# PEER key search: from the expert stream to the query stage of a hybrid decoder step

## The chip, the core and the metric

The kernel runs on one core of one Trainium2 chip. Its engines are TensorE (PE; its weight loads PEld), VectorE (DVE), ScalarE (ACT), GpSimd (POOL) and SyncE (SP), which here only starts transfers; transfers run on 16 DMA engines. The metric is the device time of one execution in microseconds. Lower is better.

## The reference

One step of a one-layer decoder on 1024 prompt rows and 32 sample rows (8 sequences of 4) of width 1024, in float32: a combined projection, sliding-window attention beside an RWKV-7 recurrence, gates, an output projection, and then the PEER layer, which the change touches. For each row and each of 8 heads two halves of a query are scored against 128 keys each; the best 16 of each half are paired, the best 16 of the 256 pairs name 16 of 16384 experts, and two rows of 1024 numbers are fetched for each:

```python
s = jnp.einsum("thcd,hcnd->thcn", q, sub_keys)
sv, si = lax.top_k(s, PEER_TOPK)
cand_s = sv[:, :, 0, :, None] + sv[:, :, 1, None, :]
cand_i = si[:, :, 0, :, None] * N_KEYS + si[:, :, 1, None, :]
best_s, best_pos = lax.top_k(cand_s, PEER_TOPK)
idx = jnp.take_along_axis(cand_i, best_pos, axis=-1)
gate = jax.nn.softmax(best_s, axis=-1)
act = jax.nn.gelu(jnp.einsum("thkd,td->thk", expert_u[idx], xt))
return jnp.einsum("thk,thkd->td", gate * act, expert_v[idx])
```

(The reshapes of the candidates to 256 columns are left out.)

## The kernel before

**Two streams in one program.** The *front* does everything up to the query scores, in five blocks of 1, 2, 2, 2 and 1 tiles of 128 rows; the last block also has the 32 sample rows. Each block goes through the stages norm, proj, att (datt), el, ch (dec), out, merge, op and qy, with a fence at the end of most phases at which all five engines meet (`fenced`, L568-572). The *expert stream* works on 66 units. A unit is one head of one tile (64 of them; unit u is head u % 8 of tile u // 8), or four heads of the sample rows folded onto 128 partitions (2). It has 8 slots, and a slot handles two of the 16 experts. GpSimd gathers one expert for each of 128 rows (8 KB a row) into one of 10 ring buffers (L2099). VectorE takes the dot product with the row (L2225), ScalarE makes a weight of it (L2285-2291), and then the value row is accumulated either by TensorE (L2338, with a diagonal made on ScalarE at L2303) or by VectorE (L2124); `owner` (L219) says which, by a fixed mix per stage. A ring buffer is free for the next gather after its accumulation.

**The order is fixed when the program is built.** `interleave` (L162) merges both streams on each engine: the front yields positions, the experts yield slots, and a table (`pace`, L125-141) says which position belongs to which slot. The table comes from assumed shares of each stage (L118) and from `FETCHED` (L122). Each engine works through its own list in order, so an instruction that waits holds up both streams on that engine.

**Ranking.** For each unit five steps find its 16 experts (L2133-2206): `keys_first` and `keys_second` find the best sixteen of each half (MAX8, FIND_INDEX8, MATCH_REPLACE8, then MAX8 and FIND_INDEX8 on what is left) and add all pairs; `pairs` finds the best sixteen of 256; `ids_first` and `ids_second` turn positions into expert numbers. `rankings` (L179) gives each step a slot of its own, as early as it may: not in el or ch, not more than a few units ahead, and not before the front has passed the unit's scores by 26 positions. A due slot, from 9 slots ahead of the unit's first on, ends the search for a better one.

**How scores reach it.** In the query stage TensorE makes one of 16 half-heads at a time, 5 positions apart (L1153-1168): 8 accumulating matmuls per half-head into bank 0 or 1, a copy to SBUF on ScalarE (L1506), and one score matmul per tile (L1149) into bank 2 or 3. ScalarE copies the scores to SBUF (L1495; L1498 for the sample rows), SyncE stores 128 KB per tile and head to HBM (L763, L765) and, at a slot that `scores_due` (L200) gives, loads the unit's 128 KB again (L2025) into one of two buffers, after waiting for the store and for the buffer (L2019-2024). In the same queue SyncE loads weights through four buffers of 512 KB (L613, 16 of them per query stage), stores rows, and loads the next block's input columns (L620). The query stage's fence waits for the last stores. `L570` in the rows is the wait at a fence.

Of the kernel before, what the change touches and what calls it, by code (L numbers as in the profile page):

```python
# [13 lines left out]
P = 128  # L14
# [156 lines left out]
STEPS = 5  # L171


def scored(u):
    q = block_of(u // PH)
    return START[q]["qy"] + 10 * (u % PH if u < TILES * PH else HU * (u - TILES * PH + 1) - 1)
# [21 lines left out]


def scores_due(u):  # L200
    slot = max(RANKED[u - 2][0] + 1.5, RANKED[u][0] - 2.0)
    while reached(slot) < scored(u) + 12 and slot < RANKED[u][0] - 0.25:
        slot += 0.25
    return slot
# [61 lines left out]
class Program:  # L266
# [30 lines left out]
    def build(self):  # L297
# [4 lines left out]
        self.s_d = dr("score_rows", [NU, P, 2 * NKEY])  # L302
# [28 lines left out]
    def signals(self):  # L331
# [58 lines left out]
        self.s_out = self.sems("s_out0", "s_out1")  # L390
        self.hrow_in, self.x2_in, self.found, self.keys_used, self.idx_by = self.sems(
            "hrow_in", "x2_in", "found", "keys_used", "idx_by")
        self.exp_by, self.gate_by, self.si_by, self.sif_by, self.dots_by = self.sems(
            "exp_by", "gate_by", "si_by", "sif_by", "dots_by")
# [6 lines left out]
        self.sc_in = self.sems("sc_in0", "sc_in1")  # L401
        self.uv_in = self.sems(*[f"uv_in{n}" for n in range(RING)])

    def buffers(self, c):
# [36 lines left out]
        self.cleft = self.sm[:].rearrange("p a k -> p (a k)")  # L441
# [113 lines left out]
        with ExitStack() as a:  # L555
# [9 lines left out]
            self.sst = s1("score_out", P, 2, 2, 2, NKEY)  # L565
            self.sqj = self.sst[:].rearrange("p a t z k -> p (a t z k)")[:, 0:D]
# [48 lines left out]
    def stages_sp(self, e):  # L615
# [19 lines left out]
        for q in range(NBK):  # L635
# [114 lines left out]
            for h in range(PH):  # L750
                if h == 3 and not last(q):
                    yield S["qy"] + 40
                    e.wait_ge(self.q_h, ends_tile(q))
                    e.wait_ge(self.q_turned, 2 * ends_tile(q))
                    for tl in range(tiles):
                        e.wait_ge(self.rows_out[tl], 32 * stored_rows(tl, q))
                    x_columns(q + 1)
                yield S["qy"] + 10 * h + 11
                e.wait_ge(self.s_by, NHALF * q + 2 * h + 2)
                for tl in range(tiles):  # L760
                    src = self.sst[:, h % 2, tl, :, :].rearrange("p a k -> p (a k)")
                    if tl < BLOCK_TILES[q]:
                        e.dma_start(self.s_d[(FIRST_TILE[q] + tl) * PH + h], src).then_inc(self.s_out[h % 2], 16)  # L763
                    else:
                        e.dma_start(self.s_d[TILES * PH + h // HU][(h % HU) * TS:(h % HU + 1) * TS, :], src[0:TS, :]  # L765
                                    ).then_inc(self.s_out[h % 2], 16)
# [7 lines left out]
    def stored(self, q, h):  # L774
        return 4 * FIRST_TILE[q] + (h // 2 + 1) * pieces_of(q)
# [3 lines left out]
    def front_pe(self, e):  # L779
# [4 lines left out]
        for q in range(NBK):  # L784
# [358 lines left out]
            def score(hc):  # L1143
                e.wait_ge(self.y_by, NHALF * q + hc + 1)
                if hc >= 2:
                    e.wait_ge(self.s_by, NHALF * q + hc - 1)
                for tl in range(tiles):
                    n = size(tl)
                    z = mm(fb[0:n, 2 + hc % 2, tl * P:(tl + 1) * P], self.qTq[:, hc % 2, tl * P:tl * P + n],  # L1149
                           self.sk[:, hc, :], start=True, stop=True)  # L1150
# [109 lines left out]
    def front_act(self, e):  # L1260
# [5 lines left out]
        for q in range(NBK):  # L1266
# [202 lines left out]
            for tl in range(tiles):  # L1469
# [5 lines left out]
                e.activation(self.sqj[0:n, :], self.xr[0:n, tl, :], ACT.Square, accum_out=self.qcol[0:n, tl, 0:1]  # L1475
# [12 lines left out]
            def score(hc):  # L1488
                h, z = divmod(hc, 2)
                e.wait_ge(self.s_done, NHALF * q + hc + 1)  # L1490
                if z == 0:
                    if h >= 2:
                        e.wait_ge(self.s_out[h % 2], 16 * self.stored(q, h - 2))
                nt = BLOCK_TILES[q]
                n = e.copy(self.sst[:, h % 2, 0:nt, z, :],  # L1495
                           fb[:, 2 + hc % 2, 0:nt * P].rearrange("p (t k) -> p t k", t=nt))
                if last(q):
                    n = e.copy(self.sst[0:TS, h % 2, nt, z, :], fb[0:TS, 2 + hc % 2, nt * P:(nt + 1) * P])  # L1498
                n.then_inc(self.s_by, 1)

            for hc in range(NHALF):
# [5 lines left out]
                if hc:  # L1507
# [971 lines left out]
```

## Time and profile before

| | us |
|---|---|
| median of 3 runs | 3877.06 |
| lowest and highest | 3874.15, 3884.37 |
| the profiled execution, its own time | 3876.08 |
| its span | 3874.3 |

The profile's page gives busy times, a timeline in slices, the chain of waits, and groups of instructions by line. Times are from the span's start. Windows show how busy each engine was in a stretch, the granted TensorE clock as a share of full speed, the mean busy share of the DMA engines (it can read a little over 1) and what they moved. A wait is named by the waiting instruction, the one it waited for, the total, the count and the longest.

### The profile page before, as it was taken

The numbers are of one execution on the slowest core, as the hardware profiler recorded it, in microseconds if no ns is written. First come the engines' busy times: TensorE is split into PE (matmuls) and PEld (weight loads), VectorE is DVE, ScalarE is ACT, GpSimd is POOL, SyncE is SP. The second block draws the span as 40 slices with busy tenths as digits, with TensorE's granted clock in tenths as the row PEclk, the third lists the DMA queues.
The fourth block names the chain that finished last, engine by engine and source line by source line (L and its number), as shares of the span: only waits on it lengthen the run. The fifth ranks groups of instructions, "written<-read, shape, count | busy, mean of one in ns | idle before, by whom it ended". The sixth has DMA issues, their size and how long they took to land.

```text
span 3874.3 us, 51091 instructions
## 1 busy us (share of the span) xinstructions
PE 2974.2 (77%) x17733; PEld 1917.9 (50%) x17733; DVE 2766.3 (71%) x5576; ACT 1440.4 (37%) x3923; POOL 1354.7 (35%) x1218
## 2 busy tenths in 40 slices
PE   6867668977887897859778897767677877766666
PEld 5846456665534564537336574544244644432221
DVE  2324878567988788668878796778677785786676
ACT  3212433234464354324353452233443353333232
POOL 0011242132345432323354433334355432434442
PEclk8878779988889998979789998888888789989888
DMA  4377757899998999989889999999889799999998
GB/s 159 120 270 294 279 203 274 312 382 366 408 379 337 385 416 417 410 354 420 355 336 407 417 422 399 418 370 384 335 307 414 309 378 401 411 420 421 412 421 331
DMA packets 262995, 1380.68 MB, mean 356 GB/s; under 512 B 33913, under 2 KB 70521, under 8 KB 126402
## 3 DMA queue, kind: packets, MB, share of 16 engines
q0 software_dynamic: 152064, 1107.36, 70.4%
q1 hardware_dynamic: 110674, 270.07, 18.7%
q8 instruction: 140, 2.29, 0.2%
q14 instruction: 117, 0.96, 0.1%
HBM read 1345.64 MB, written 32.70 MB: 356 GB/s over the span
## 4 chain that ended last, share of the span: by engine, by line
PE 32%; DMA 29%; DVE 11%; issue 7%; ACT 3%; POOL 3%; SPq 2%; DVEq 0%; POOLq 0%; ACTq 0%
DMA ring<-in_uv_dram,expert_id 21%; PE acc L2338 11%; PE front L1107 5%; DMA weights_in<-in_w_all_dram 5%; PE front L815 4%; PE front L964 3%; DVE ring L2225 3%; PE front L1162 2%; DVE y_dve L2124 2%; PE front L1125 2%; POOL ring L2099 2%; DMA score_rows<-score_out 1%; PE front L796 1%; DMA s_unit<-score_rows 1%; DMA h_tile<-in_final_g_dram 1%
## 5 line engine op out<-in xcount | busy, mean ns | idle before, releaser
L2099 POOL DMA_INDIRECT ring<-in_uv_dram,expert_id x1056 | 1232.4, 1167 | 2358.5 <-PE acc L2338 1226.5
L2225 DVE CUSTOM_DVE_ANT_0 ring<-ring,h_tile 128x1024 f32<-128x1024 f32 x1056 | 1279.6, 1228 | 359.1 <-DMA ring<-in_uv_dram,expert_id 323.8
L2338 PE MATMUL acc<-ring,diag 128*128 128x512 f32 (+1 forms) x2472 | 1302.3, 668 | 296.3 <-ACT diag L2303 213.7
L2338 PEld LDWEIGHTS acc<-ring,diag 128*128 128x128 f32 (+1 forms) x2472 | 486.1, 208 | 897.5 <-issue 492.7
L2124 DVE SCALAR_TENSOR_TENSOR y_dve<-ring,weights,y_dve 128x1024 f32<-128x1024 f32 x429 | 550.5, 1283 | 43.3 <-ACT weights L2291 27.1
L2285 ACT ACTIVATE acts<-dots 128x2 f32<-128x2 f32 x528 | 107.2, 203 | 991.4 <-DVE dots L2225 981.5
L815 PE MATMUL front<-hT,weights_in 128*128 128x257 f32 (+6 forms) x1600 | 311.2, 352 | 36.0 <-DVE hT L1574 25.6
L1162 PE MATMUL front<-h2T,weights_in 128*128 128x256 f32 (+2 forms) x1280 | 266.5, 367 | 62.5 <-DMA weights_in<-in_w_all_dram 61.1
L815 PEld LDWEIGHTS front<-hT,weights_in 128*128 128x128 f32 (+2 forms) x1600 | 268.0, 192 | 91.8 <-DVE hT L1574 28.7
L1162 PEld LDWEIGHTS front<-h2T,weights_in 128*128 128x128 f32 x1280 | 232.3, 210 | 115.2 <-issue 92.3
L2303 ACT ACTIVATE diag<-ident,weights 128x128 f32<-128x128 f32 x593 | 221.4, 391 | 117.2 <-PE acc L2338 87.2
L2291 ACT ACTIVATE weights<-acts,gate 128x1 f32<-128x1 f32 x1056 | 254.1, 288 | 17.2
L1107 PE MATMUL front<-hT_again,weights_in 128*128 128x256 f32 (+2 forms) x1280 | 242.9, 347 | 9.6 <-DMA weights_in<-in_w_all_dram 7.6
L1107 PEld LDWEIGHTS front<-hT_again,weights_in 128*128 128x128 f32 x1280 | 214.1, 193 | 42.3 <-issue 16.3
L2285 ACT ACT_TABLE_LOAD x141 | 180.9, 1283 | 6.9 <-DVE dots L2225 4.4
L1125 PE MATMUL front<-weights_in,big 128*128 128x512 f32 (+1 forms) x288 | 145.7, 662 | 43.2 <-DMA weights_in<-in_w_all_dram 23.2
L1125 PEld LDWEIGHTS front<-weights_in,big 128*128 128x128 f32 (+1 forms) x288 | 56.4, 202 | 131.5 <-issue 81.1
L1289 ACT ACTIVATE praw<-front,bias 128x257 f32<-128x257 f32 (+5 forms) x70 | 30.5, 436 | 178.8 <-PE front L815 178.7
L1814 DVE TENSOR_TENSOR gated<-sig,front 128x256 f32<-128x256 f32 (+2 forms) x80 | 29.1, 372 | 83.3 <-PE front L1107 82.0
L2225 DVE DVE_READ_ACCUMULATOR2_ANT dots<- 128x1 f32 x1056 | 87.1, 82 | 0.0
L857 PE MATMUL front<-kT,qT 64*128 64x128 f32 x128 | 38.1, 394 | 63.6 <-DVE sc L1627 36.8
L2138 DVE MAX8 top_s<-s_unit 128x8 f32<-128x128 f32 x132 | 31.8, 282 | 72.6 <-DMA s_unit<-score_rows 72.3
(333 smaller groups left out, 3544.6 us busy)
## 6 DMA issues: line engine op xcount, KB each, us to landing
weights_in<-in_w_all_dram SPq DMA_DIRECT2D x340, 512.0 KB, 8.8
ring<-in_uv_dram,expert_id POOLq DMA_INDIRECT x1056, 11.9
s_unit<-score_rows SPq DMA_DIRECT2D x66, 128.0 KB, 10.2
score_rows<-score_out SPq DMA_DIRECT2D x64, 128.0 KB, 10.1
sub_keys<-in_sub_keys_dram SPq DMA_DIRECT2D x5, 1024.0 KB, 18.1
h_tile<-in_final_g_dram SPq DMA_DIRECT2D x9, 512.0 KB
x_rows<-in_x_dram SPq DMA_DIRECT2D x8, 512.0 KB, 11.2
x_rows<-x_rows SPq DMA_DIRECT2D x8, 512.0 KB, 7.7
```

Source lines behind the costliest of these rows:

```text
L815: z = mm(fb[0:rows, m % 4, lo:1 + N], w[:, k, 0:rows], self.hT[:, k, lo:1 + N], start=(k == 0), stop=(k == KT - 1))
L964: z = mm(out[h, half[k]], lhsT[h, half[k]], rhs[h, half[k]], start=start, stop=stop)
L1107: z = mm(fb[:, s % FB, 0:N], w[:, at + k, :], of[:, k, 0:N], start=(k == 0), stop=(k == count - 1))
L1125: z = mm(fb[0:n, 2 * tl + d, :], merged[:, k, tl * P:tl * P + n], w[:, d * 512:(d + 1) * 512], start=(k == 0), stop=(k == KT - 1))
L1162: z = mm(fb[:, hc % 2, 0:N], w[:, k, :], self.h2T[:, k, 0:N], start=(k == 0), stop=(k == KT - 1))
L2099: e.indirect_dma_start(out=self.ring[:, kk % RING, :], out_offset=None, in_=self.i["uv"], in_offset=bass.IndirectOffsetOnAxis(ap=self.idx[ ...
L2124: e.scalar_tensor_tensor(out=self.ya[:], in0=v, scalar=w, in1=self.ya[:], op0=ALU.mult, op1=ALU.add).then_inc(self.dve_acc, 1)
L2225: n = e.tensor_tensor_reduce(part, part, self.hrow[:, m % 2, :], 1.0, 0.0, ALU.mult, ALU.add, self.dot[:, z, k:k + 1])
L2285: ch(e.activation(self.act[:, z, ks], self.dot[:, z, ks], ACT.Gelu))
L2291: e.mul(self.wt[:, z, k:k + 1], self.act[:, z, k:k + 1], self.gate[:, z, k:k + 1]).then_inc(self.wt_by, 1)
L2303: e.mul(self.diag[:, (n - 1) % 4, 0:w], places[:], self.wt[:, z, k:k + 1]).then_inc(self.diag_by, 1)
L2338: z = e.matmul(self.acc[0:n, d, :], self.diag[:, (at - 1) % 4, 0:n], self.ring[:, kk % RING, D + d * 512:D + (d + 1) * 512], start=first, ...
```

## The change

VectorE searches both halves' scores in the query stage, straight from PSUM, per head for all tiles of the block. Values and positions of 16 units stay in SBUF. The score buffer in HBM, its stores and loads, ScalarE's score copies and their semaphores go. The scores use four PSUM banks (two in the last block, where the sample rows take the others), and TensorE waits until VectorE has read those that it will overwrite. Ranking has three steps left, from one slot later on; a step may be placed when the front has passed the search by 3 positions. The pair addition moves into `pairs`. ScalarE's cast of the positions (`ids_cast`) waits for the search and for the unit before; its square of the rows goes to another buffer. `SHARES`, `FETCHED` and `MIXES` stay.

```diff
-STEPS = 5
+STEPS = 3
+TOPS = 2 * PH
...
+def keyed_at(u):
+    q, h = scored(u)
+    return START[q]["qy"] + 10 * h + 13
...
-            due = SLOTS * u - 9 + n
+            due = SLOTS * u - 8 + n
             while slot < due and (stage_at(slot) in ("el", "ch") or u >= slot // SLOTS + AHEAD - 1
-                                  or reached(slot) < scored(u) + 26):
+                                  or reached(slot) < keyed_at(u) + 3):
                 slot += 1
...
-        self.sc = sb("s_unit", P, 2, 2, NKEY)
-        self.sm = sb("s_left", P, 2, NKEY)
-        self.sv = sb("top_s", P, 2, TOPK)
-        self.si = sb("top_i", P, 2, TOPK, dt=U32)
+        self.sv = sb("top_s", P, TOPS, 2, TOPK)
+        self.si = sb("top_i", P, TOPS, 2, TOPK, dt=U32)
...
-                yield S["qy"] + 10 * h + 11
-                e.wait_ge(self.s_by, NHALF * q + 2 * h + 2)
                 for tl in range(tiles):
-                    src = self.sst[:, h % 2, tl, :, :].rearrange("p a k -> p (a k)")
-                    if tl < BLOCK_TILES[q]:
-                        e.dma_start(self.s_d[(FIRST_TILE[q] + tl) * PH + h], src).then_inc(self.s_out[h % 2], 16)
...
-            for h in range(2):
-                e.wait_ge(self.s_out[h], 16 * self.stored(q, PH - 2 + h))
             yield from self.fenced(e, q, "oq", S["qy"] + 82)
...
+    def score_bank(self, q, hc):
+        return 2 + hc % 2 if last(q) else 2 + hc % 4
...
             def score(hc):
+                h, held = hc // 2, 1 if last(q) else 2
                 e.wait_ge(self.y_by, NHALF * q + hc + 1)
-                if hc >= 2:
-                    e.wait_ge(self.s_by, NHALF * q + hc - 1)
+                if h >= held:
+                    e.wait_ge(self.s_by, PH * q + h - held + 1)
...
-            def score(hc):
-                h, z = divmod(hc, 2)
-                e.wait_ge(self.s_done, NHALF * q + hc + 1)
...
-                n = e.copy(self.sst[:, h % 2, 0:nt, z, :],
-                           fb[:, 2 + hc % 2, 0:nt * P].rearrange("p (t k) -> p t k", t=nt))
...
             e.wait_ge(self.q_h, FIRST_TILE[q] + tiles)
+            for h in range(PH):
+                units = [((FIRST_TILE[q] + tl) * PH + h, self.score_bank(q, 2 * h), tl * P) for tl in range(BLOCK_TILES[q])]
+                if last(q) and h % HU == HU - 1:
+                    units.append((TILES * PH + h // HU, 4, 0))
+                each = [(n % 2, u % TOPS, z, fb[:, bank + z, at:at + NKEY]) for n, (u, bank, at) in enumerate(units)
+                        for z in range(2)]
+                yield S["qy"] + 10 * h + 12
+                e.wait_ge(self.s_done, NHALF * q + 2 * h + 2)
+                for u, _, _ in units:
+                    if u >= TOPS:
+                        e.wait_ge(self.keys_used, u - TOPS + 1)
+                        e.wait_ge(self.sif_by, u - TOPS + 1)
+                for n, y, z, keys in each:
+                    ch(e.max(out=self.sv[:, y, z, 0:8], in_=keys))
+                ch.settle()
+                yield S["qy"] + 10 * h + 12.3
+                for n, y, z, keys in each:
+                    ch(e.max_index(out=self.si[:, y, z, 0:8], in_max=self.sv[:, y, z, 0:8], in_values=keys))
+                    ch(e.match_replace(out=self.kleft[:, n, z, :], in_to_replace=self.sv[:, y, z, 0:8], in_values=keys,
+                                       imm_value=-3.0e38))
+                ch.settle()
+                e.sem_inc(self.s_by, 1)
+                yield S["qy"] + 10 * h + 12.6
+                for n, y, z, keys in each:
+                    ch(e.max(out=self.sv[:, y, z, 8:16], in_=self.kleft[:, n, z, :]))
+                ch.settle()
+                yield S["qy"] + 10 * h + 12.9
+                for n, y, z, keys in each:
+                    ch(e.max_index(out=self.si[:, y, z, 8:16], in_max=self.sv[:, y, z, 8:16],
+                                   in_values=self.kleft[:, n, z, :]))
+                ch.settle()
+                e.sem_inc(self.keyed, 1)
             yield from self.fenced(e, q, "oq", S["qy"] + 82)
...
     def experts_sp(self, e):
-        rows, scores = self.rows_sp(e), self.scores_sp(e)
...
+        yield from self.rows_sp(e)
...
+        def pairs(u):
+            q, h = scored(u)
+            sv = self.sv[:, u % TOPS, :, :]
+            ch.settle()
+            e.wait_ge(self.keyed, PH * q + h + 1)
...
-        steps = (keys_first, keys_second, pairs, ids_first, ids_second)
+        steps = (pairs, ids_first, ids_second)
...
         def ids_cast(u):
-            e.wait_ge(self.si_by, u + 1)
-            e.copy(self.sif[:], self.si[:]).then_inc(self.sif_by, 1)
+            q, h = scored(u)
+            e.wait_ge(self.keyed, PH * q + h + 1)
+            if u:
+                e.wait_ge(self.idx_by, u)
+            e.copy(self.sif[:], self.si[:, u % TOPS, :, :]).then_inc(self.sif_by, 1)
```

## Rows read from the trace of the kernel before

**Rows 1.** The page's first line.

```profile
span 3874.3 us, 51091 instructions
```

**Rows 2.** Windows: length; busy PE, PEld, DVE, ACT, POOL (instructions); clock; DMA share; GB/s.

```profile
325.00:784.00 459.00, 357.35 (x3137) 273.69 (x3138) 337.05 (x609) 174.44 (x395) 114.28 (x100) 0.84 0.73 272
...
916.00:1040.00 124.00, 116.41 (x429) 80.92 (x428) 99.86 (x237) 50.68 (x142) 43.38 (x38) 0.97 0.97 392
...
1040.00:1148.00 108.00, 90.75 (x236) 43.67 (x236) 92.48 (x233) 61.18 (x176) 41.32 (x37) 0.82 0.94 370
...
1854.00:1975.00 121.00, 92.23 (x238) 45.68 (x239) 101.39 (x251) 57.53 (x181) 45.11 (x37) 0.78 0.90 361
...
2206.00:2333.00 127.00, 111.78 (x443) 84.54 (x442) 119.16 (x262) 63.89 (x131) 45.66 (x38) 0.94 1.02 421
...
3456.00:3874.00 418.00, 273.68 (x496) 93.01 (x496) 291.56 (x569) 127.30 (x421) 166.61 (x150) 0.88 0.97 398
```

**Rows 3.** Windows: query stages of blocks 1 to 4, VectorE's entry to fence.

```profile
787.70:900.50 112.80, 82.96 (x360) 64.05 (x358) 75.41 (x162) 34.38 (x109) 33.32 (x29) 0.89 0.98 392
1580.30:1719.70 139.40, 95.54 (x379) 68.85 (x377) 86.09 (x178) 35.24 (x120) 43.90 (x37) 0.87 0.96 392
2400.10:2551.70 151.60, 106.00 (x375) 71.94 (x374) 105.39 (x221) 40.56 (x139) 50.07 (x43) 0.85 1.01 417
3317.80:3455.40 137.60, 100.55 (x389) 62.24 (x388) 111.00 (x240) 41.67 (x162) 52.89 (x48) 0.89 1.02 421
```

**Rows 4.** DMA queues from 842 to 856 us, and the page's DMA issues.

```profile
q0 software_dynamic: 709, 5.15, 88.2%
q1 hardware_dynamic: 711, 0.68, 14.1%
...
s_unit<-score_rows SPq DMA_DIRECT2D x66, 128.0 KB, 10.2
score_rows<-score_out SPq DMA_DIRECT2D x64, 128.0 KB, 10.1
```

**Rows 5.** Timeline of VectorE, unit 0: start, us, line, operation, [idle before].

```profile
247.11 0.49 DVE L2138 MAX8 top_s<-s_unit 128x8 f32<-128x128 f32 x2 [19.00 <-DMA s_unit<-score_rows]
...
249.50 0.49 DVE L2154 MAX8 top_s<-s_left 128x8 f32<-128x128 f32 x2 [0.62 <-DVE s_left L2145]
...
250.47 0.29 DVE L2158 FIND_INDEX8 top_i<-top_s,s_left 128x8 uint32<-128x128 f32 x1
...
250.91 0.42 DVE L2161 TENSOR_TENSOR cand<-top_s 128x256 f32<-128x256 f32 x1
...
256.63 0.17 DVE L2201 SCALAR_TENSOR_TENSOR expert_id<-pick 128x16 uint32<-128x16 f32 x1
```

**Rows 6.** Windows of line L2138 alone: query stages of blocks 1 and 4.

```profile
787.70:900.50 112.80, 1.44 (x6) 0.89 0.98 392
...
3317.80:3455.40 137.60, 1.92 (x8) 0.89 1.02 421
```

**Rows 7.** VectorE's groups by shape: busy us, mean ns.

```profile
L2161 DVE TENSOR_TENSOR cand<-top_s 128x256 f32<-128x256 f32 x66 | 28.1, 426 | 10.4 <-DVE top_i L2158 1.0
...
L1814 DVE TENSOR_TENSOR gated<-sig,front 128x256 f32<-128x256 f32 x48 | 19.5, 417 | 28.4 <-PE front L1107 27.1 <-DVE s_left L2145 0.5 <-ACT sig L1463 0.2
```

**Rows 8.** Timeline of ScalarE in the first query stage.

```profile
238.90 0.27 ACT L1495 COPY score_out<-front 128x128 f32<-128x128 f32 x1
...
258.87 0.27 ACT L1495 COPY score_out<-front 128x128 f32<-128x128 f32 x1
...
312.77 0.27 ACT L1495 COPY score_out<-front 128x128 f32<-128x128 f32 x1
...
324.14 1.06 ACT L1274 ACTIVATE sq<-hT 128x1028 f32<-128x1028 f32 x1 [11.10 <-SPq L570]
```

**Rows 9.** Waits of the whole span: us in total, times, longest.

```profile
DVE top_s L2138 <- DMA s_unit<-score_rows: 72.3, 6, 19.1
...
ACT score_out L1495 <- DMA score_rows<-score_out: 37.6, 4, 15.8
```

More of the change, by code:

```diff
@@ L197 @@
 RANKED = rankings()
[L200 to L204, printed above, removed]
 def late(s):
@@ L389, in signals @@
         self.rows_out = self.sems("rows_out0", "rows_out1", "rows_out2")
[L390 to L394, printed above, removed]
+        self.hrow_in, self.x2_in, self.found, self.keyed, self.keys_used, self.idx_by = self.sems(
+            "hrow_in", "x2_in", "found", "keyed", "keys_used", "idx_by")
+        self.exp_by, self.gate_by, self.sif_by, self.dots_by = self.sems(
+            "exp_by", "gate_by", "sif_by", "dots_by")
         self.xa, self.wt_by, self.diag_by, self.pe_acc, self.dve_acc = self.sems(
@@ L749, in stages_sp @@
                 e.dma_start(self.h2_d[row:row + n, :], self.h[0:n, tl % 2, :]).then_inc(self.rows_out[tl], 16)
[L750 to L757, printed above, removed]
-                yield S["qy"] + 10 * h + 11
-                e.wait_ge(self.s_by, NHALF * q + 2 * h + 2)
-                for tl in range(tiles):
-                    src = self.sst[:, h % 2, tl, :, :].rearrange("p a k -> p (a k)")
-                    if tl < BLOCK_TILES[q]:
-                        e.dma_start(self.s_d[(FIRST_TILE[q] + tl) * PH + h], src).then_inc(self.s_out[h % 2], 16)
-                    else:
-                        e.dma_start(self.s_d[TILES * PH + h // HU][(h % HU) * TS:(h % HU + 1) * TS, :], src[0:TS, :]
-                                    ).then_inc(self.s_out[h % 2], 16)
+            if not last(q):
+                yield S["qy"] + 40
+                e.wait_ge(self.q_h, ends_tile(q))
+                e.wait_ge(self.q_turned, 2 * ends_tile(q))
+                for tl in range(tiles):
+                    e.wait_ge(self.rows_out[tl], 32 * stored_rows(tl, q))
+                x_columns(q + 1)
             yield S["qy"] + 81.5
@@ L1506, in front_act @@
                 e.copy(self.qTq[:, hc % 2, 0:N], fb[:, hc % 2, 0:N]).then_inc(self.y_by, 1)
-                if hc:
-                    yield S["qy"] + 5 * hc + 2.5
-                    score(hc - 1)
-            yield S["qy"] + 80.5
-            score(NHALF - 1)
-            e.wait_ge(self.s_by, NHALF * (q + 1))
+            e.wait_ge(self.y_by, NHALF * (q + 1))
             yield from self.fenced(e, q, "oq", S["qy"] + 82)
@@ L2003, in experts_sp @@
     def experts_sp(self, e):
-        rows, scores = self.rows_sp(e), self.scores_sp(e)
-        a, b = next(rows, None), next(scores, None)
-        while a is not None or b is not None:
-            if b is None or (a is not None and a <= b):
-                yield a
-                a = next(rows, None)
-            else:
-                yield b
-                b = next(scores, None)
-    def scores_sp(self, e):
-        def score_rows(u):
-            if u < TILES * PH:
-                q, h = block_of(u // PH), u % PH
-                e.wait_ge(self.s_out[h % 2], 16 * self.stored(q, h))
-            else:
-                for z in range(2):
-                    e.wait_ge(self.s_out[z], 16 * self.stored(NBK - 1, HU * (u - TILES * PH) + 2 + z))
-            if u >= 2:
-                e.wait_ge(self.keys_used, u - 1)
-            e.dma_start(self.sc[:, u % 2, :, :].rearrange("p a k -> p (a k)"), self.s_d[u]
-                        ).then_inc(self.sc_in[u % 2], 16)
-        yield 0.0
-        score_rows(0)
-        yield 0.7
-        score_rows(1)
-        for u in range(2, NU):
-            yield scores_due(u)
-            score_rows(u)
+        yield from self.rows_sp(e)
     def rows_sp(self, e):
@@ L2163, in keys_second @@
                                sv[:, 1, :].unsqueeze(1).to_broadcast([P, TOPK, TOPK]), ALU.add))
-        def pairs(u):
             ch.settle()
+            e.sem_inc(self.keys_used, 1)
             if u:
```

58 lines of the change are left out of this document (10 added, 48 removed).

## The prediction

> **What bounds the kernel now.** I read four views in this order: busy time by stage, the waits, the DMA queues, and the timeline of the first unit. The span is 3874.3 us [rows 1]. In the windows by stage, block 1 (from 325 us on) moves 272 GB/s at a DMA share of 0.73: the fetch is not its limit. From block 2 on the stages between the query stages sit at 361 to 421 GB/s, share 0.90 to 1.02, and the tail at 0.97 [rows 2]. 1.02 is the most that any stage shows, so from there on the gathered expert rows set the pace, VectorE close behind: 119.16 of 127 us busy in the merge of block 3 [rows 2]. The four late query stages, each taken from VectorE's entry to the fence that ends it, are at 0.96 to 1.02 too, but there VectorE is busy only 67 to 81% [rows 3]. That idle time is what the change wants to fill, so it decides the case.
>
> Why do query stages hold up the front as well? In 14 us of block 1's query stage the gather queue got 709 packets through and SyncE's queue 711 [rows 4]: one for one, so a small packet of SyncE's queue costs the turn of an 8 KB one. A score transfer is 128 KB [rows 4], 128 packets of 1 KB by the code, and the weights wait behind it in the same queue.
>
> **The change, part by part.** The terms are summed against the profiled execution (3876.08 us, 1 us under the median of 3877.06), whose span is 1.8 us shorter.
>
> *Key search into the query stage.* The first unit shows the price: from the first MAX8 at 247.11 to the last FIND_INDEX8 at 250.76, less an idle 0.62, 3.0 us [rows 5]. The instructions are the same before and after, only their source is now PSUM. A query stage of two tiles gets 16 units, 48 us; the last one (8 units and 2 of the decode rows) 30 us; the first 24 us. What leaves these stages is the key search that already ran there: 3, 3, 4 and 4 units (L2138 appears 6 times in the first of them and 8 in the last, two per unit), 9, 9, 12 and 12 us [rows 6].
>
> *Ranking is packed closer.* The planner places one step per slot, as early as its rules allow, and allows none in the stages el and ch. By its table of positions the late query stages hold 15, 18, 22 and 23 slots. With five steps per unit that is about 3 to 4.5 units, with three steps 5 to 7.5. Following its rules I get 2, 2.5, 2.5 and 3 more units ranked inside them. What is left of a unit (pairs and ids) takes 250.91 to 256.80, 5.9 us [rows 5]: 12, 15, 15 and 18 us more. The diff leaves the owners of the accumulations alone, so VectorE keeps half of these too.
>
> *Sum on VectorE.* Block 1: 75.4 + 48 - 9 + 12 = 126 us of work in a stage that took 112.8. Block 2: 86.1 + 48 - 9 + 15 = 140 in 139.4. Block 3: 105.4 + 48 - 12 + 15 = 156 in 151.6. Block 4: 111.0 + 30 - 12 + 18 = 147 in 137.6 [rows 3]. VectorE becomes the bound of all four. Its best stage is 94% busy, with semaphore gaps inside its chains [rows 2]; my 3.0 and 5.9 us contain such gaps, so I divide by 0.97: 130, 144, 161 and 151.5 us, or 17 + 5 + 9 + 14 = **45 us lost**. Divided by 1 it is 28, by 0.88 it is 105: these are the ends. What is queued behind the key search on VectorE is the expert stream: dot products, so ScalarE's weights, so TensorE's accumulations, so the ring slots that the gathers wait for. TensorE may run two heads ahead of VectorE (one in block 4), so its scores should rarely wait; I take that at nothing, covered by that lead, and up to 3 us a head in block 4 (24 us) if the lead is gone.
>
> *The PSUM source.* VectorE's 128x256 TENSOR_TENSOR took 417 ns with one operand in PSUM (L1814) and 426 ns with both in SBUF (L2161) [rows 7]. So I take no surcharge; no row shows MAX8 on PSUM, so the bounds are -9 ns an instruction and, as a guess to the other side, a quarter of its 280 ns. The Trainium skill says otherwise ("VectorE: DVE Perf Modes", the section on the TRN2 errata): a fixed 58 cycles from SBUF and 120 from PSUM, and its rules for kernel authors advise a copy to SBUF where many operations follow. By its 62 cycles at 0.96 GHz the sum would be an estimated 23 us worse.
>
> *First query stage.* ScalarE copied the second half of unit 0's scores at 238.90, and VectorE began on them only when they had come back from HBM, at 247.11; ScalarE, and with it TensorE's front, stood behind that until 258.9 [rows 5, 8]. Direct reads give 8 us. At the stage's end the last score copy began at 312.77, but SyncE released the fence at 324.1, after the last store had landed [rows 8]; VectorE's last unit takes 3 us in its place, another 8 us. In between, eight stores and two loads less ahead of the weights: 4 us. Together **20 us gained**; DMA and experts don't bound this stage, so the front carries it on. The bounds are 8 and 30.
>
> *DMA removed elsewhere.* 66 loads and 64 larger stores of 128 KB go, plus 8 small ones [rows 4]. At 418 GB/s one is 0.31 us of the engines' time. The stores lie in the query stages, where VectorE now sets the pace, and give nothing there. Of the loads some 50 lie elsewhere: 16 us, of which three quarters in saturated stages, **12 us**. Bounds: 0 and 16.
>
> *VectorE relieved outside.* Some 45 units' key search, 135 us, leaves the other stages and the tail. Where the DMA share is 1.02 this gives nothing: the rows just wait in the ring. In attention of blocks 2 and 3 (0.94 and 0.90) and the projection of block 2 (0.97) [rows 2] it can lift the share towards 1.02: 8.5 + 14 + 6 = 28 us at most, nothing at least. The softmax chain holds the share down as well, so I take 18. Block 1 gives 5 of the 16 us of key search that leave it, the tail 3: **26 us**.
>
> *Waits that go.* VectorE's 72.3 us for scores and ScalarE's 37.6 us for stores [rows 9] lie in stages costed above; what is late next there is VectorE itself. The fence now waits for VectorE instead of a store; that is in the sum. ScalarE's copies and SyncE's issues cost nothing, since neither engine ends those stages. The new waits on used buffers point 16 units back and are met long before.
>
> Sum: +45 - 20 - 12 - 26 = -13 us, **3863 us**.
>
> **Rivals.**
> *1. VectorE's work fits under the gathers* (for it: its 19 to 33% idle time; against it: 126 to 156 us of work in 113 to 152 us). Then the stages fall to what the engines must move, share times length over 1.02 less some 20 removed transfers: 101, 124, 143 and 133 us, 41 us gained. With the 58 us of the other terms: 3777 us. Chance 0.14.
> *2. Query stages stretched: slower.* Each head is now a block of 6 us on VectorE (two units) with no dot product between; the ring holds 10 rows, TensorE and ScalarE hold some of them, and when the block ends the gathers have run dry, so VectorE meets an empty ring. At 88% it loses 105 us and, with the outside relief halved, gains 45: 3936 us. It decides from about 95% down, where loss and gain are equal. For it: in block 1 VectorE was 67% busy with the gathers saturated, so it does wait for rows; against it: 94% in the merge [rows 2, 3]. Chance 0.22.
> *3. Even*: the outside relief is hidden, since DMA or the front's chain holds those stages; 45 lost, 20 + 12 + 5 gained: 3884 us. Chance 0.15.
> *4. PSUM reads cost a quarter more*: 58 units with 6 such reads, 348 times 70 ns, 24 us in the stages where VectorE binds: 3887 us. This is what the Trainium skill's rule, in the section named above, would make of it. The rows speak against it: chance 0.04.
>
> **How the numbers follow.** The forecast has the remaining 0.45; its own range is 3835 to 3905 (the division by 1 or by 0.93, the relief between 8 and 36). Three runs span 10 us, so 0.3% (12 us) is about what a measurement tells from no change. The forecast falls to faster by over 0.3% in 58% of its cases, to no change in 28%, to slower in 14%; rival 1 is faster; rival 2 slower; rivals 3 and 4 are split about evenly between no change and slower. Faster 0.40, same 0.23, slower 0.37. A range with at most 2 in 10 outside reaches towards both far rivals without holding them whole: 3795 to 3930.
>
> **What would show it.** In the windows, late query stages of 130, 144, 161 and 151 us with VectorE over 90% busy and the DMA share down to 0.85 to 0.9; MAX8 on PSUM at about 280 ns; the first gather near 250 us and block 1's norm near 305; attention at a share near 1. The prediction is wrong if VectorE stays under 85% in those stages while they get longer (rival 2, and the ring's waits show it), if they get shorter (rival 1), if the first three instructions take over 330 ns (rival 4), or if the stages between them don't move (rival 3).

## The result and the profile after

The changed kernel takes 3895.22 us (median of 8 runs, 3887.94 to 3907.0) against 3879.2 us for 8 runs of the kernel before: a ratio of 1.0043 (95% interval 1.0032 to 1.0054), slower by 0.43%. The forecast was 3863 us, faster by 0.4%; the time lies in its range, on the other side of no change. The profiled execution of after took 3895.93 us, so the two traces stand 19.8 us apart in their spans, against 16 us between the medians.

The page of after, first line, and busy times:

```profile
span 3894.1 us, 50643 instructions
...
PE 2983.9 (77%) x17733; PEld 1920.0 (49%) x17733; DVE 2763.7 (71%) x5576; ACT 1422.5 (37%) x3834; POOL 1349.9 (35%) x1218
```

VectorE has no more to do than before (2766.3 us busy there): the search is the same instructions. So the question is only where it does them. The windows of the late query stages, VectorE's entry to the fence as in [rows 3]; columns as in [rows 2]:

```profile
774.50:906.30 131.80, 90.99 (x364) 67.23 (x362) 119.26 (x409) 32.44 (x100) 34.15 (x30) 0.88 0.86 329
1581.80:1726.90 145.10, 95.24 (x356) 65.64 (x354) 129.76 (x428) 35.67 (x116) 38.69 (x35) 0.85 0.90 360
2409.40:2574.40 165.00, 108.50 (x368) 71.73 (x366) 149.46 (x465) 42.34 (x137) 46.12 (x43) 0.85 0.92 364
3325.50:3484.30 158.80, 105.66 (x397) 63.55 (x396) 142.45 (x385) 46.18 (x147) 54.81 (x48) 0.86 0.97 387
sum 600.70, PE 400.38 PEld 268.15 DVE 540.93 ACT 156.64 POOL 173.78; mean PE 100.10 PEld 67.04 DVE 135.23 ACT 39.16 POOL 43.44
```

Read three columns against [rows 3]. The lengths went from 541.4 us in all to 600.7: 59 us lost. VectorE's busy share went from 67 to 81% to 89 to 91%, in every stage nearly the same. The DMA share went the other way, from 0.96 to 1.02 down to 0.86 to 0.97: the bound has changed hands. The waits inside block 1's query stage show it from GpSimd's side. After, then before:

```profile
POOL ring L2066 <- DVE y_dve L2091: 58.5, 11, 13.2
ACT acts L2231 <- DVE dots L2168: 56.8, 9, 10.0
...
POOL ring L2066 <- PE acc L2284: 14.4, 6, 3.3
```

```profile
POOL ring L2099 <- PE acc L2338: 45.0, 9, 20.9
...
POOL ring L2099 <- DVE y_dve L2124: 14.7, 3, 5.5
ACT acts L2285 <- DVE dots L2225: 10.8, 6, 4.2
```

The gathers now wait for VectorE's accumulations (58.5 us instead of 14.7), and ScalarE waits for its dot products (56.8 instead of 10.8). One head's search in the timeline of VectorE, block 1:

```profile
785.94 0.89 DVE L1820 MAX8 top_s<-front 128x8 f32<-128x128 f32 x4 [5.37 <-PE front L1133]
786.87 0.09 DVE L1824 MATCH_VALUE_LOAD top_i<-top_s,front 128x8 f32 x1
...
791.47 1.23 DVE L2168 CUSTOM_DVE_ANT_0 ring<-ring,h_tile 128x1024 f32<-128x1024 f32 x1 [0.19 <-DVE top_i L1835]
```

Four maxima in a row, then the rest; 5.5 us pass until the next dot product, for two units. The first query stage and its end, in the timelines of GpSimd and ScalarE:

```profile
248.21 1.17 POOL L2066 DMA_INDIRECT ring<-in_uv_dram,expert_id  x1 [140.64 <-DVEq L2147]
...
306.34 2.01 ACT L1257 ACTIVATE sq<-hT 128x1028 f32<-128x1028 f32 x2 [7.09 <-DVEq L562]
```

The first gather leaves at 248.21, and block 1's norm starts at 306.34 instead of 324.14 [rows 8]: 17.8 us gained. The attention stages of blocks 2 and 3 and the merge of block 3:

```profile
1047.00:1159.00 112.00, 89.45 (x236) 44.96 (x236) 78.71 (x155) 61.41 (x175) 39.95 (x36) 0.82 0.92 369
1866.00:1987.00 121.00, 91.26 (x236) 46.78 (x236) 80.68 (x158) 61.47 (x178) 44.74 (x37) 0.79 0.90 360
2218.00:2340.00 122.00, 110.08 (x443) 83.78 (x442) 109.69 (x204) 67.06 (x138) 45.93 (x38) 0.96 1.02 421
```

In attention VectorE has 14 and 21 us less to do than in [rows 2], and the DMA share is where it was, 0.92 and 0.90 against 0.94 and 0.90. Block 3's attention takes 121 us in both kernels, block 2's 112 us against 108. The merge of block 3 is 5 us shorter (122 against 127) at the same 421 GB/s, so some 2 MB less were moved there; the loads that are gone would fit that. Last, VectorE's groups by shape on the new source (`front` is PSUM, `keys_left` SBUF):

```profile
L1824 DVE FIND_INDEX8 top_i<-top_s,front 128x8 uint32<-128x128 f32 x132 | 38.3, 290 | 0.0
...
L1835 DVE FIND_INDEX8 top_i<-top_s,keys_left 128x8 uint32<-128x128 f32 x132 | 35.4, 285 | 0.0
L1820 DVE MAX8 top_s<-front 128x8 f32<-128x128 f32 x132 | 29.9, 285 | 30.4 <-PE front L1133 28.9 <-DVE expert_id L2144 1.4
L1831 DVE MAX8 top_s<-keys_left 128x8 f32<-128x128 f32 x132 | 29.5, 281 | 5.0 <-DVE keys_left L1825 0.5
```

So reading the scores from PSUM costs these instructions 4 to 5 ns each.

### The profile page after: what moved, and what is told of

It is laid out like the page before. It is cut to its first block, busy times and chain, and to the rows that moved or that the text cites. A ratio compares the mean times of both kernels' runs of the same rounds, so it can differ in the third digit from the quotient of the medians.

```text
span 3894.1 us, 50643 instructions
## 1 busy us (share of the span) xinstructions
PE 2983.9 (77%) x17733; PEld 1920.0 (49%) x17733; DVE 2763.7 (71%) x5576; ACT 1422.5 (37%) x3834; POOL 1349.9 (35%) x1218
## 4 chain that ended last, share of the span: by engine, by line
PE 27%; DMA 23%; DVE 21%; issue 8%; ACT 3%; POOL 3%; SPq 1%; DVEq 0%; POOLq 0%; ACTq 0%
DMA ring<-in_uv_dram,expert_id 19%; PE acc L2284 9%; DVE ring L2168 6%; PE front L795 4%; PE front L1087 4%; DVE y_dve L2091 4%; DMA weights_in<-in_w_all_dram 4%; PE front L944 3%; PE front L1105 2%; POOL ring L2066 2%; DVE top_i L1835 1%; DVE top_i L1824 1%; DVE keys_left L1825 1%; PE front L776 1%; SPq L715 1%
## 5 line engine op out<-in xcount | busy, mean ns | idle before, releaser
L2284 PE MATMUL acc<-ring,diag 128*128 128x512 f32 (+1 forms) x2472 | 1315.8, 675 | 332.3 <-ACT diag L2249 249.5
L1145 PE MATMUL front<-h2T,weights_in 128*128 128x256 f32 (+2 forms) x1280 | 257.4, 358 | 14.4 <-DMA weights_in<-in_w_all_dram 13.1
L1133 PE MATMUL front<-sub_keys,queryT 128*128 128x128 f32 (+1 forms) x288 | 52.8, 299 | 48.2 <-DVEq L1828 29.3
```

The costliest lines, as they stand in the source:

```text
L1145: z = mm(fb[:, hc % 2, 0:N], w[:, k, :], self.h2T[:, k, 0:N], start=(k == 0), stop=(k == KT - 1))
L2284: z = e.matmul(self.acc[0:n, d, :], self.diag[:, (at - 1) % 4, 0:n], self.ring[:, kk % RING, D + d * 512:D + (d + 1) * 512], start=first, ...
```

## The experiments

Two theories were set against each other. **W:** VectorE's total work became the bound of the late query stages, and what it was relieved of elsewhere had been hidden. **R:** the order of the work did it, that is, head blocks without a dot product and a stop at the fence, so that the gathers ran out of free slots. In the table, "late stages" is the sum of the four windows in the run's own profile; the ratio is to the kernel before, run beside it. Beside the three groups of experiments the kernel before had medians of 3883.9, 3879.7 and 3881.4 us, so where a gain by the medians and one by the ratios differ, the ratios are the better guide.

| run | median, us | ratio (95% interval) | late stages, us |
|---|---|---|---|
| before | 3879.2 | 1 | 541.4 |
| after | 3895.22 | 1.0043 (1.0032 to 1.0054) | 600.7 |
| e1: ranking out of the query stages | 3828.73 | 0.9857 (0.9836 to 0.9877) | 523.1 |
| e2: the same in before | 3893.49 | 1.0019 (1.0001 to 1.0036) | 535.0 |
| e3: after, no key search | 3808.5 | 0.9798 (0.9777 to 0.9819) | 502.2 |
| e4: before, no key search | 3872.48 | 0.9969 (0.9957 to 0.998) | 543.1 |
| e5: fence waits later | 3893.8 | 1.0035 (1.0024 to 1.0046) | 598.8 |
| e6: more accumulations on TensorE | 3860.18 | 0.9941 (0.9924 to 0.9957) | 564.0 |
| e7: loads put back | 3910.47 | 1.0074 (1.0057 to 1.0091) | 602.3 |
| e8: search spread out | 3888.6 | 1.0021 (1.0009 to 1.0033) | 596.9 |
| e9: e1 and e5 | 3831.5 | 0.9862 (0.9838 to 0.9885) | 520.8 |
| e10: e1 and e6 | 3820.68 | 0.9843 (0.982 to 0.9865) | 515.2 |
| e11: e1, e5 and e8 | 3829.54 | 0.9861 (0.9838 to 0.9884) | 524.9 |

**e1: the ranking out of the late query stages.**

```diff
-            while slot < due and (stage_at(slot) in ("el", "ch") or u >= slot // SLOTS + AHEAD - 1
+            while slot < due and (stage_at(slot) in ("el", "ch") or stage_at(slot) == "qy" and u >= PH or u >= slot // SLOTS + AHEAD - 1
```

> The changed kernel, with the ranking (pairs and ids) barred from the query stages of blocks 1 to 4 as it already is from el and ch: by the planner's table 11, 13, 15 and 15 of its steps go to the projection and attention stages after them, some 22, 26, 30 and 30 us of VectorE's work, 107 us in all. Theory W (the late query stages grew by 59 us because VectorE's total work in them became the bound, at 90% busy): they shrink to what the DMA engines must move, 111, 128, 149 and 151 us by share times length over 1.02, 40 to 60 us less in all, and the projections, where VectorE is now 73% busy, give back at most 15: 3835 to 3870 us. Rival R (not the total but the order: head blocks of 5.3 us without a dot product, and the last block ahead of the fence, leave the gathers without free slots): the stages shrink by less than 20 us, 3875 to 3895.

This is the largest effect of a single edit that leaves the work whole. Its late query stages:

```profile
780.30:894.50 114.20, 89.35 (x365) 68.42 (x364) 101.58 (x353) 23.16 (x84) 35.16 (x30) 0.87 0.95 381
1571.20:1693.30 122.10, 89.38 (x352) 64.07 (x350) 108.27 (x360) 22.98 (x91) 38.19 (x35) 0.88 1.01 419
2371.20:2517.40 146.20, 103.28 (x368) 69.31 (x367) 124.70 (x386) 26.31 (x107) 45.95 (x43) 0.86 0.99 408
3281.80:3422.40 140.60, 100.43 (x392) 61.12 (x390) 117.48 (x305) 29.79 (x117) 57.50 (x48) 0.87 1.01 422
```

VectorE's busy time falls by 541 - 452 = 89 us and the stages by 78, until the DMA share is back at 0.95 to 1.01. The time is 6 us below W's range (66 us gained between the medians, 72 by the ratios); R's 20 us is passed by far. Little of the 89 us came back: in the same spans the time outside these four stages rose from 3894.1 - 600.7 = 3293 to 3834.0 - 523.1 = 3311 us, 18 us for 89 of work. So in the changed kernel ranking is dear in a query stage and cheap behind it. This version beats both kernels, by 1.4% and 1.9%.

**e2: the control.** The same line, in the kernel before.

> The kernel before, with the same bar on the ranking in its query stages (there the ranking is all five steps of a unit, the key search too). A control for the run above: VectorE was only 67 to 81% busy in these stages and the DMA share was 0.96 to 1.02, so theory W expects no gain from taking work out of them, 3868 to 3890 us against 3879. If it gains 25 us or more, the ranking hurts a query stage in another way than by VectorE's total (its semaphore chains, say), and W alone is not enough.

Its late stages hold 319.57 us of VectorE's work instead of 377.9 [rows 3], and the time goes the other way, up by 0.19%. The median is 3.5 us above the expected 3868 to 3890, the ratio (3887 us for 3879) inside it: no gain, as W expected. Where the gathers bind, work taken off VectorE was worth nothing. It is the change that made the planner's old habit, a step as early as its rules allow, expensive.

```profile
sum 535.00, PE 377.48 PEld 260.88 DVE 319.57 ACT 126.83 POOL 186.98; mean PE 94.37 PEld 65.22 DVE 79.89 ACT 31.71 POOL 46.74
```

The stages are 6 us shorter, and the time outside them rose from 3874.3 - 541.4 = 3333 to 3899.6 - 535.0 = 3365 us. This execution is 8 us above its run's median, so the 32 us are rough; but that ranking is cheap behind the query stages is shown for the changed kernel alone, whose projections the key search has left.

**e3 and e4: the price of the key search in either place.** e3, then e4 (the same bound on each of the four loops over the halves):

```diff
-                        for z in range(2)]
+                        for z in range(2) if u < TOPS]
```

```diff
-            for half in range(2):
+            for half in range(0 if u else 2):
                 ch(e.max(out=sv[:, half, 0:8], in_=sc[:, z, half, :]))
```

> The changed kernel without the key search of all units from 16 on (left out: their eight-wide maxima, positions and replacements; the values and positions of units 0 to 15 are used again, the semaphores stay). Half of the key search of block 1's query stage and all of the later ones goes: 24, 48, 48 and 30 us. The price of the key search in its new place. Theory W: VectorE's work falls to that of before or below, the stages go back to 541 us or less in all, 50 to 70 us gained: 3825 to 3845. Rival R says nearly the same here (no head blocks either), and 20 us less if the last block ahead of the fence was not the cause. With the run below it gives the price of the same work in both places.

> The kernel before without the key search of all units from 1 on (left out: the same instructions; unit 0's values and positions are used again; loads, stores, copies and semaphores stay). The price of the key search in its old place: 65 units of 2.5 to 3.0 us, of which 14 lie in late query stages. The prediction's term (26 us of relief outside the query stages, mostly in attention) expects 3845 to 3857 us. The rival (relief hidden: the front's chain and the DMA engines hold those stages) expects a gain under 12 us, 3867 to 3882.

By the pages, e3 takes 2763.7 - 2636.5 = 127 us of VectorE's busy time away and gains 87 us between the medians (95 by the ratios, 1.0043 - 0.9798 of 3880). e4 takes 2766.3 - 2599.9 = 166 us away and gains 12 (0.9969). The same instructions cost some 0.7 us per us in the new place and 0.07 in the old one. e3 went below what either theory gave (3825 to 3845): the expectation let the stages fall back to about 541 us, but without the search three of the four fall to the gathers' own limit. Block 1's, which keeps half of its search, comes close.

```profile
772.40:888.90 116.50, 87.84 (x365) 66.11 (x365) 100.76 (x282) 32.89 (x102) 33.63 (x30) 0.91 0.93 373
1566.40:1681.70 115.30, 88.49 (x351) 63.15 (x349) 88.94 (x170) 35.65 (x115) 38.28 (x35) 0.93 1.02 420
2365.70:2501.40 135.70, 103.64 (x369) 69.07 (x368) 109.82 (x210) 42.90 (x138) 50.34 (x43) 0.89 1.02 419
3260.50:3395.20 134.70, 101.34 (x394) 62.53 (x392) 115.02 (x224) 46.31 (x147) 53.69 (x48) 0.87 1.01 421
sum 502.20, PE 381.32 PEld 260.85 DVE 414.54 ACT 157.74 POOL 175.94; mean PE 95.33 PEld 65.21 DVE 103.63 ACT 39.44 POOL 43.98
```

Shares of 1.01 and 1.02 in three stages, 502 us in all: rival 1 of the prediction had worked out 101 + 124 + 143 + 133 = 501 us for query stages in which VectorE does not bind. The sum agrees by luck: stage by stage the figures are 15.5 us too low, 8.7 and 7.3 too high and 1.7 too low. e4, the kernel before without the search, still takes 543 us in these stages. So the rest of the change there (no score stores, loads and copies, three steps of ranking for five) was worth 543 - 502, about 40 us; which part gave it was not tested. With the search in the stage VectorE's work takes all of that, and 59 us more. For e4, the last two query stages and the sum of the four, then the attention stages of blocks 2 and 3:

```profile
2407.30:2558.40 151.10, 103.11 (x372) 69.42 (x372) 96.65 (x164) 40.57 (x141) 51.85 (x43) 0.85 1.01 416
3320.00:3456.80 136.80, 101.52 (x393) 63.15 (x392) 100.50 (x176) 41.55 (x162) 56.06 (x48) 0.88 1.02 421
sum 543.10, PE 384.76 PEld 267.84 DVE 343.47 ACT 151.78 POOL 189.84; mean PE 96.19 PEld 66.96 DVE 85.87 ACT 37.94 POOL 47.46
...
1042.00:1150.00 108.00, 88.61 (x232) 43.69 (x232) 83.57 (x175) 59.52 (x175) 43.09 (x37) 0.80 0.93 367
1857.00:1979.00 122.00, 92.30 (x240) 45.72 (x240) 91.25 (x187) 57.33 (x181) 45.24 (x38) 0.79 0.91 361
```

In attention there are 9 and 10 us less work for VectorE than in [rows 2], and 108 and 122 us against 108 and 121. The relief that the prediction counted on is not there.

**e5: later waits at the fence.** TensorE, ScalarE and GpSimd call this in place of `fenced` at the end of the query stage, with `to` of 9, 3 and 10:

```diff
+    def fenced_late(self, e, q, phase, pos, to):
+        yield pos
+        e.sem_inc(self.fence, 1)
+        yield pos + (1.5 if last(q) else to)
+        e.wait_ge(self.fence, 5 * fence_no(q, phase))
```

> The changed kernel; at the fence that ends the query stages of blocks 0 to 3, TensorE, ScalarE and GpSimd signal where they did but wait for the fence 7.5, 1.5 and 8.5 positions later in their programs, so that they go on with one or two slots of experts while VectorE finishes its last head (TensorE stood 19.7, 19.8 and 13.2 us there, and the gathers stopped for 13 to 17). Theory W (VectorE's work sets these stages): VectorE has no less to do, so 0 to 15 us gained, from a fuller ring behind the fence: 3880 to 3897. Rival R (the gathers run dry at the fence): about four more rows per fence, some 10 us each, 25 to 40 us gained: 3855 to 3870.

The three engines did go on past their signal. The gathers at the end of block 1's query stage and behind it, before, after, then e5:

```profile
905.14 0.94 POOL L2099 DMA_INDIRECT ring<-in_uv_dram,expert_id  x1 [15.16 <-PE acc L2338]
...
924.58 0.96 POOL L2099 DMA_INDIRECT ring<-in_uv_dram,expert_id  x1 [12.11 <-PE acc L2338]
```

```profile
893.35 0.94 POOL L2066 DMA_INDIRECT ring<-in_uv_dram,expert_id  x1 [5.02 <-DVE y_dve L2091]
910.89 1.01 POOL L2066 DMA_INDIRECT ring<-in_uv_dram,expert_id  x1 [16.60 <-PE acc L2284]
...
930.64 0.94 POOL L2066 DMA_INDIRECT ring<-in_uv_dram,expert_id  x1 [12.10 <-PE acc L2284]
```

```profile
904.51 0.94 POOL L2072 DMA_INDIRECT ring<-in_uv_dram,expert_id  x1 [1.36 <-PE acc L2290]
914.05 1.11 POOL L2072 DMA_INDIRECT ring<-in_uv_dram,expert_id  x1 [8.60 <-DVE y_dve L2097]
933.86 0.94 POOL L2072 DMA_INDIRECT ring<-in_uv_dram,expert_id  x1 [18.71 <-PE acc L2290]
```

The stop of 16.6 us at the fence is gone, and the time is the same within the intervals. The stop moved: 8.6 us go to a wait for VectorE, and the next wait, for TensorE's accumulations behind the fence, grew from 12.1 to 18.7 us, 27.3 us together against 28.7. Nor did the change bring this stop: before has 15.2, 18.9 and 22.7 us of it at the fences of blocks 1 to 3, after 16.6, 17.5 and 13.5, though VectorE was less busy before. So it is not what made the late stages longer.

**e6: three of four accumulations on TensorE.**

```diff
-         "op": "pe dve pe dve pe dve pe dve", "qy": "pe dve pe dve pe dve pe dve",
+         "op": "pe dve pe dve pe dve pe dve", "qy": "pe pe dve pe pe pe dve pe",
```

> The changed kernel with three of four accumulations of the query stages on TensorE instead of two of four: by the table of owners 7, 10, 12 and 11 fewer on VectorE in the four late stages, 40 times 1.29 us, 51 us of its work. Theory W: the stages shrink by the work over 0.9, or until the DMA engines or TensorE bind: 35 to 55 us gained, 3840 to 3860. Rival R: gain below 15 us, 3880 or more. If TensorE becomes the bound (66 to 69% busy now, each accumulation 2.2 us there, so up to 85%), the gain is smaller and TensorE's share shows it.

35 us gained between the medians, 40 by the ratios: at the lower end of W's 35 to 55 (the median is 0.2 us above its 3860). The first and the last of its late stages, and their sum:

```profile
778.40:904.70 126.30, 98.66 (x389) 71.70 (x388) 112.66 (x404) 35.26 (x109) 34.63 (x30) 0.91 0.89 344
...
3303.50:3449.70 146.20, 112.70 (x440) 67.28 (x439) 129.07 (x374) 50.40 (x158) 56.59 (x48) 0.93 1.01 415
sum 564.00, PE 440.99 PEld 288.40 DVE 497.61 ACT 171.65 POOL 181.09; mean PE 110.25 PEld 72.10 DVE 124.40 ACT 42.91 POOL 45.27
```

There are 43 us less of VectorE's work and the stages are 37 us shorter: nearly one for one, with VectorE again 88% busy (498 of 564). In the last of them the DMA share is back at 1.01.

**e7: the loads put back, unused.**

```diff
+        for u in range(2, NU):
+            yield RANKED[u][0] - 2.0
+            if u >= 4:
+                e.wait_ge(self.spare_in[u % 2], 16 * (u // 2 - 1))
+            e.dma_start(self.spare[:, u % 2, :], self.i["uv"][u * P:(u + 1) * P, 0:2 * NKEY]
+                        ).then_inc(self.spare_in[u % 2], 16)
```

> The changed kernel with 64 loads put back that nothing uses: 128 KB each as 128 rows of 1 KB, on SyncE's queue, 2 slots ahead of each unit's ranking, about where before loaded the scores. The price of the removed loads by themselves, which the prediction put at 12 us of gain for some 50 of them outside the query stages (0.31 us each and three quarters of them in saturated stages). By that, and nothing in the query stages, 12 us slower than the changed kernel: 3903 to 3911 us. Rival (such loads are hidden where VectorE or the front's chain is the bound): 3890 to 3900. Rival the other way (each of the 128 packets takes the turn of an 8 KB packet, so a load costs more than its bytes): 3915 or more.

It is slower than after by 15 us between the medians, 12 by the ratios: the prediction's 12. The late stages take 602.3 us against 600.7, so the loads cost next to nothing where VectorE binds and their price elsewhere. That each small packet costs the turn of an 8 KB one, as the prediction read [rows 4], would have given 3915 us or more by the expectation; it did not come.

**e8: the search spread out.** In blocks 1 to 4, but for the last head; the first line lets a unit's ranking begin only after the spread search:

```diff
-    return START[q]["qy"] + 10 * h + 13
+    return START[q]["qy"] + 10 * h + (20 if q and h < PH - 1 else 13)
...
+                gap = 2.5 if q and h < PH - 1 else 0.3
...
-                yield S["qy"] + 10 * h + 12.3
+                yield S["qy"] + 10 * h + 12 + gap
```

> The changed kernel with the four steps of each head's key search 2.5 positions apart instead of 0.3 in blocks 1 to 4 (the last head of a block as it was), so that expert work of VectorE comes between them; the same instructions in all. Theory W: the same work in the stage, no change, 3885 to 3905 us. Rival R (the 5.3 us block without a dot product lets the ring run dry): 20 us or more gained, 3875 or less.

7 us gained between the medians, 8.5 by the ratios, and the intervals just touch; W's 3885 to 3905 holds. The sum of its late stages:

```profile
sum 596.90, PE 398.14 PEld 267.50 DVE 534.48 ACT 153.93 POOL 177.60; mean PE 99.54 PEld 66.88 DVE 133.62 ACT 38.48 POOL 44.40
```

With the later ranking they hold 6.5 us less of VectorE's work (534.5 against 540.9), so even these few us need not come from the order, and they are far from R's 20. With e1 and e5 that is the end of R as the main cause.

**e9, e10, e11: edits together.**

> The changed kernel with the ranking barred from the late query stages (3829 us by itself) and the fence wait of TensorE, ScalarE and GpSimd moved later (no gain by itself, where VectorE was the bound). With the ranking out, the DMA share in these stages is 0.95 to 1.01, and TensorE still stands 14 to 17 us at each fence while the gathers stop for 12 to 16. Theory W (what binds decides): now the gathers are the bound, so the rows fetched during the wait count, 10 to 35 us gained over 3829: 3795 to 3820. Rival (the rows that wait in the ring only shift the stall behind the fence): 3822 to 3835.

> The changed kernel with the ranking barred from the late query stages and three of four accumulations there on TensorE, the two edits that each relieve VectorE (66 and 35 us gained by themselves). Theory W: after the first VectorE no longer binds (DMA share 0.95 to 1.01), so the second gives little, 0 to 12 us: 3817 to 3830. If the gains add up (another 25 us or more, 3804 or less), VectorE still set the pace there.

> Ranking barred, fence waits later, and the four steps of each head's key search 2.5 positions apart. Theory W: with VectorE's total no longer the bound, the order of its work can count a little more than the 5 us that it gave in the changed kernel: 0 to 15 us below the run with the first two. Rival: no difference to that run beyond 5 us.

e9 is a miss for W: the DMA engines were the bound in e1's query stages, yet the rows fetched during the wait gave nothing (0.9862 against 0.9857), as its rival said. The gathers around block 1's fence, e1, then e9:

```profile
898.87 0.94 POOL L2066 DMA_INDIRECT ring<-in_uv_dram,expert_id  x1 [11.68 <-PE acc L2284]
...
920.78 0.96 POOL L2066 DMA_INDIRECT ring<-in_uv_dram,expert_id  x1 [13.74 <-PE acc L2284]
```

```profile
896.08 1.13 POOL L2072 DMA_INDIRECT ring<-in_uv_dram,expert_id  x1 [5.67 <-DVE y_dve L2097]
916.87 0.98 POOL L2072 DMA_INDIRECT ring<-in_uv_dram,expert_id  x1 [19.65 <-PE acc L2290]
```

The two waits are 25.4 us together in e1 and 25.3 in e9: at this fence the stall only shifted behind it. e11, 2 us below e9, adds nothing that can be told from none. e10 is the fastest run that leaves the work whole, 3820.68 us, 1.6% below before, but its interval overlaps e1's, so that e6 adds anything to e1 is not shown; by itself e6 gave 35 us. That is W's 3817 to 3830, far from the 3804 or less of gains that add up. Its late stages, 515.2 us, are near the 502 of e3, with VectorE at 80% (409.79 of 515.2) and the DMA share at 1.01 to 1.02 in the last two:

```profile
2357.10:2498.30 141.20, 116.69 (x409) 75.73 (x408) 112.11 (x375) 30.77 (x118) 45.42 (x42) 0.92 1.02 419
3261.30:3401.20 139.90, 112.80 (x440) 67.78 (x438) 104.95 (x294) 33.99 (x128) 55.14 (x48) 0.92 1.01 421
sum 515.20, PE 430.98 PEld 286.59 DVE 409.79 ACT 117.85 POOL 176.97; mean PE 107.75 PEld 71.65 DVE 102.45 ACT 29.46 POOL 44.24
```

## Why the prediction was wrong

It had the mechanism of the query stages, and the sign of the sum came out wrong through two terms. The sum by what was measured is +59.3 - 17.8 - 12 - 9.7 = +19.8 us, where 9.7 is what the other three leave of the difference in spans, against +45 - 20 - 12 - 26 = -13.

- **"VectorE relieved outside: 26 us": the step that failed.** The trace leaves 59.3 - 17.8 - 12 - 19.8 = 9.7 us for it, and e4 gives 12 us for 166 us of work. The prediction argued that less work for VectorE "can lift the share towards 1.02" in attention. It took a VectorE that is 84 to 86% busy in a stage below the full DMA share [rows 2] for one that holds the stage. It doesn't hold it: after has it 70 and 67% busy there, e4 77 and 75%, and yet neither attention stage got shorter and neither share rose by more than 0.01. The ends of the windows show the rest. Block 1 from its norm, then blocks 2 and 3 from the fence before them, each up to VectorE's next entry, took 463.6, 679.8 and 680.4 us before and 468.2, 675.5 and 682.5 after: the three that were to give 23 of the 26 us gave nothing, even with the loads gone. What was gained came in block 4 (766.1 to 751.1) and in the tail (418.9 to 409.8), of which the tail was expected to give 3. e7's loads put 6.4 and 2.2 us of that back; e4, with 33 and 15 us less of VectorE's work there than before (after has 47 and 31 less), takes 761.6 and 419.3. What the rest of this gain is, no run says. The prediction itself named what else could hold them ("the softmax chain holds the share down as well") and then took two thirds of the most. That TensorE's and ScalarE's chain is what holds attention was not tested. This is rival 3 as far as it goes: with 59 us lost for 45, its 3884 us become 3898.
- **"45 us lost" was 59: a size.** The forecast gave 130, 144, 161 and 151.5 us, and the stages took 131.8, 145.1, 165.0 and 158.8. The pieces were nearly right: by the windows of line L2105 5, 5, 6 and 7 units are ranked there against 3, 3, 3 and 4 before (2, 2.5, 2.5 and 3 more expected), and a head takes 5.5 us (6 expected). What was too good is the divisor. The 569 us of work that it added up (idle gaps in the search included; the trace counts 541 us busy) in 600.7 us are 0.947, the 94% of its best stage [rows 2]; the text had this number and raised it to 0.97. By 0.94 the term is 605 - 541 = 64 us and the forecast 6 us slower than before. Its rival 2 even names 95% as the point where loss and gain are equal.
- **"First query stage: 20 us"** measured 17.8 us at block 1's norm; the first gather at 248.21 ("near 250"), the norm at 306.34 ("near 305").
- **"DMA removed elsewhere: 12 us"**: e7 puts it at 12 to 15, and shows, as the text said, that the loads cost next to nothing where VectorE sets the pace (602.3 against 600.7 us).
- **"I take no surcharge" for PSUM**: nearly right, 4 to 5 ns on 281 to 285. The Trainium skill ("VectorE: DVE Perf Modes", the section on the TRN2 errata) would have it at 62 cycles, an estimated 65 ns at its 0.96 GHz; the traces of this case don't agree. Rival 4 is out.
- **Rival 1** had the floor right in the sum (501 against 502 in e3), by luck stage by stage, but not that the change would reach it. **Rival 2** asked for VectorE under 85% in stretched stages; it is 90%, and e5, which moved the stop at the fence, and e8, which broke up the head blocks, gave little or nothing.

One thing was in reach and not asked: the prediction priced the closer ranking at 60 us of work in the very stages that it called VectorE-bound, and treated it as part of the change. It was a planner's rule of one line (e1).

## What to carry to other kernels

When work moves to an engine's "idle" time, price it in both places: what it costs where it lands is set by that stage's bound, and what it frees where it leaves is nothing unless a run or a wait shows that the engine held that stage. After moving one piece of work, look at what else an early-as-possible planner puts in the same stage, and move that out. A stop at a fence or a dry ring next to a busy engine need not be what costs the time: look whether the kernel before has it too, and where the wait goes when it is mended.

## Unexpected

VectorE was the bound at 90% busy: the four stages of after lie between 89 and 91%, whatever their length, and e6's, at 88% in all, give back nearly one for one. What fills the other tenth was not tested; the semaphore steps within its chains would be the first guess. The fence was the other surprise: after blocks 1 to 3 TensorE stood 13 to 20 us there and the gathers 13 to 17, and moving that stop changed nothing, neither where VectorE was the bound (e5) nor where the DMA engines were (e9).
